# Storing a convolution's blocks from ScalarE instead of from SyncE in an eight-core encoder kernel

## The chip, the cores and the metric

The kernel runs on the 8 cores of one Trainium2 chip. Each core has a tensor engine (PE), a vector engine (DVE), a scalar engine (ACT), GpSimd (POOL) and SyncE (SP), which here only issues transfers. The transfers of one core run on its 16 DMA engines. The cores share the work by tokens and don't talk to each other. The time is that of the slowest core, in microseconds (us) of one execution on the chip: a median of 1171.61 us over 3 runs (1170.99 to 1171.93).

## The reference, cut to what matters

Two layers of a streaming encoder: sliding-window attention, then a Conformer convolution module. The change lies in the second.

```python
def conv_tail(u_padded, g, w_dw, b_dw, ln_g, ln_b, w_out):
    c = lax.conv_general_dilated(u_padded, w_dw[:, None, :], window_strides=(1,), padding='VALID',
                                 feature_group_count=CONV_CH, ...)      # depthwise, width 31
    c = layer_norm(c + b_dw, ln_g, ln_b)                                # over the 2048 channels
    return (jax.nn.silu(c) * jax.nn.silu(g)) @ w_out

# layer 2:  a, b, g = split(x @ conv_w_in, 3);  u = a * sigmoid(b)
#           x <- layer_norm(ALPHA * x + conv_tail(u, g, ...))
```

Each core computes 1024 tokens of the prompt and two short streams. It needs every channel of the convolution's result c before it can normalise a token.

## The kernel before, in words

The stages follow each other. Attention, its output projection and the first layer norm fill the span up to some 588 us. Then come 16 rounds, one for each tile of 128 channels, `ct` 0 to 15, up to some 997 us. Then the layer norm, the gate and the last projection run in 9 tiles of tokens.

**A round.** PE's order is written out in `conv_order`. In round `ct` PE projects x to parts a, b and g of channel tile `ct` (L745, weights `cw`), each in three ranges of tokens, and between them does the depthwise convolution (L757) of channel tile `ct - 2`, in 4 blocks. Block k belongs to tile k // 4, so round `ct` has blocks 4 (ct - 2) to 4 (ct - 2) + 3. Round 15 has tile 13's four blocks and then tile 14's, and blocks 60 to 63 follow it.

**Weights.** POOL loads `cw` for tile `ct + 2` once PE is done with round `ct` (`load_cw`, L1270; two buffers). These loads and those of the last projection's weights `Wk` (L1274) go through one queue of transfers, q0, in order. In round 2 POOL also asks for `Wk0`, which stands in that queue between the weights of rounds 4 and 5.

**A block of the convolution.** ACT copies the result with its bias into `cst[k % 8]` (L937), then writes its square (L940, signal `c_act`). DVE adds both into running sums (L1172, L1174), after which PE may use that bank again. The block has to change its layout, from phases of time on the partitions to channels on the partitions. This goes through DRAM: `cst` to `cs` (L516, signal `c_st`), then `cs` to `Cn` (L521, signal `c_ld`). DVE reads `Cn` after the last round (L1234) and for its last quarter needs all 16 tiles.

**SP's list.** SP issues one long list in the order written. For each `ct` it waits until u of the tile is ready (`fix_pool`), stores u to DRAM (`us`, L531), waits for that, loads it back in another layout (`Up`, L536), then stores the four blocks of tile `ct - 1` (`results_out`), each after its `c_act`, and loads them back (`results_in`), each after its `c_st`. PE needs the `Up` of tile `ct` in round `ct + 2`. Tiles 13, 14 and 15 come at the end of the list.

Of the kernel before, what the change touches and what calls it, by code (L numbers as in the profile page):

```python
# [165 lines left out]
def build_nc():  # L166
    nc = bass.Bass("TRN2", target_bir_lowering=False)
    pe, act, dve, pool, sp = nc.tensor, nc.scalar, nc.vector, nc.gpsimd, nc.sync
# [33 lines left out]
    cs = [nc.dram_tensor("cs%d" % i, [4, 128, 280], BF, kind="Internal").ap() for i in range(2)]  # L202
# [113 lines left out]
    cst = []  # L316
# [74 lines left out]
    def sem(name):  # L391
        return nc.alloc_semaphore(name=name)
# [16 lines left out]
    c_st = [sem("c_st%d" % i) for i in range(8)]  # L409
    us_st = [sem("us_st%d" % i) for i in range(2)]  # L410
    c_ld = [sem("c_ld%d" % i) for i in range(2)]
# [22 lines left out]
    e_pool, conv_pe, c_act, s1_dve, s2_dve = (sem(x) for x in ("e_pool", "conv_pe", "c_act", "s1_dve", "s2_dve"))  # L434
# [34 lines left out]
    def sync_engine():  # L469
# [40 lines left out]
        def results_out(ct):  # L510
            for b in range(4):
                sp.wait_ge(c_act, 4 * ct + b + 1)
                if ct >= 2 and b == 0:
                    sp.wait_ge(c_ld[ct % 2], 64 * (ct // 2))
                k = (4 * ct + b) % 8
                sp.dma_start(out=cs[ct % 2][b], in_=cst[k][:]).then_inc(c_st[k], 16)  # L516

        def results_in(ct):
            for b in range(4):
                sp.wait_ge(c_st[(4 * ct + b) % 8], 16 * (ct // 2 + 1))  # L520
                sp.dma_start(out=Cn[32 * b:32 * b + 32, ct, :, :],  # L521
                             in_=cs[ct % 2][b].rearrange("(s c) t -> c s t", s=4)).then_inc(c_ld[ct % 2], 16)
# [3 lines left out]
        for ct in range(16):  # L526
            sp.wait_ge(fix_pool, ct + 1)
            if ct >= 2:
                sp.wait_ge(up_ld[(ct - 2) % 3], 16 * ((ct - 2) // 3 + 1))
            for b in range(4):  # L530
                sp.dma_start(out=us[ct % 2].rearrange("(s c) b t -> b c s t", s=4)[b],  # L531
                             in_=Ust[ct % 2][32 * b:32 * b + 32, :, :]).then_inc(us_st[ct % 2], 16)
            sp.wait_ge(us_st[ct % 2], 64 * (ct // 2 + 1))
            if ct >= 3:
                sp.wait_ge(conv_pe, 4 * (ct - 2))
            sp.dma_start(out=Up[ct % 3][:], in_=us[ct % 2]).then_inc(up_ld[ct % 3], 16)  # L536
            if 1 <= ct < 14:
                results_out(ct - 1)
                results_in(ct - 1)
        results_out(13)  # L540
        results_in(13)
        results_out(14)
        results_out(15)
# [293 lines left out]
    def scalar_engine():  # L837
# [5 lines left out]
        for ev in EV:  # L843
# [22 lines left out]
            elif ev[0] == "score":  # L866
                k = ev[1]
# [11 lines left out]
            elif ev[0] == "value" and ev[2]:  # L879
                k = ev[1]  # L880
# [52 lines left out]
        def depthwise_out(k):  # L933
            act.wait_ge(conv_pe, k + 1)
            if k >= 8:
                act.wait_ge(c_st[k % 8], 16 * (k // 8))
            act.activation(out=cst[k % 8][:], in_=pc[k % 2][:, 0:NC], func=AF.Identity, bias=bpoly[:, k:k + 1], scale=1.0)  # L937
            if k >= 2:
                act.wait_ge(s2_dve, k)
            act.activation(out=sq[k % 2][:], in_=pc[k % 2][:, 0:NC], func=AF.Square, bias=bpoly[:, k:k + 1],  # L940
                           scale=1.0).then_inc(c_act, 1)

        for ct in range(16):
            for part, r in conv_order(ct):
                if part == "b":
                    half_tanh(ct, r)
                elif part == "g":
                    gate(ct, r)
                    if ct == 0 and r == 0:
                        x1_cast(8)  # L950
                    if ct == 0 and r == 1:
                        x1_evac(8)
                elif part == "c":
                    depthwise_out(r)
                elif part == "u":
                    act.wait_ge(ut_pe, r + 1)
                    act.activation(out=ut_sb[:, 512 * r:512 * r + 512], in_=pU[:, 512 * r:512 * r + 512], func=AF.Copy,
                                   scale=0.5).then_inc(ut_act, 1)
        for b in range(4):
            depthwise_out(60 + b)  # L960
# [316 lines left out]
    def gpsimd_engine():  # L1277
# [127 lines left out]
        for n in range(8):  # L1405
# [4 lines left out]
            if n == 0:  # L1410
                pool.wait_ge(lnb_ld, 16)
            pool.tensor_tensor(out=x32e[n % 3][0:m, :], in0=x32e[n % 3][0:m, :], in1=lnBe[0:m, :],
                               op=OP.add).then_inc(ne_pool, 1)

    sync_engine()
    tensor_engine()
    scalar_engine()
    vector_engine()
    gpsimd_engine()
# [118 lines left out]
```

## Time and profile before

| what | value |
|---|---|
| median of 3 runs | 1171.61 us |
| the profiled execution: its time, its span | 1173.5 us, 1172.5 us |
| spans of the cores 0 to 7 | 1170.8, 1167.6, 1172.5, 1168.2, 1169.9, 1165.3, 1169.0, 1166.6 us |
| busy share of the span | PE 94%, DVE 51%, ACT 37%, POOL 30% |
| the queues' share of 16 DMA engines | q0 (POOL's) 44.8%, q1 (SP's) 17.4% |

The profile is of core 2, the slowest. Its numbers are of one execution, which took 1.9 us more than the median. In rows of a timeline an "SPq" row is the issue of a transfer, not its run. A row that merges several gives the first one's start and the time up to the last one's end.

### The profile page before, as it was taken

To read this page: it belongs to the slowest core of one execution; us is meant where nothing else is said; L and a number is where in the kernel's file an instruction comes from. 1 tells how busy PE (TensorE), PEld (TensorE's weight loads), DVE (VectorE), ACT (ScalarE), POOL (GpSimd) and SP (SyncE) were. 2 spreads that over 40 slices of the span, in tenths; PEclk is the share of its full clock that TensorE was granted. 3 is DMA by queue.
4 is the path that set the end of the run, shared out by engine and by line. 5 is a ranking of instruction groups with operands and counts; after the bars stand their busy time and mean duration, and the time that the engine had idled before them with its cause. 6 is when DMAs were issued, how large, how long until landed. Compare 5 with 4: busy or idle time off the path is not lost.

```text
span 1172.5 us, 20706 instructions; the slowest of 8 cores (1165.3 to 1172.5 us)
## 1 busy us (share of the span) xinstructions
PE 1105.3 (94%) x7111; PEld 624.3 (53%) x7168; DVE 595.4 (51%) x1120; ACT 436.2 (37%) x916; POOL 348.6 (30%) x315
## 2 busy tenths in 40 slices
PE   3999999999999999999999999999999998569996
PEld 1544444445555654444566666666666665324442
DVE  1411566667878527777303323222222336279996
ACT  1311565656555312222212222222222224357773
POOL 2211111112322330000024433333344445116565
PEclk9999999999999999999999999999999999769998
DMA  9996454094555396336267998666667775952333
GB/s 141 160 156 103 68 73 61 14 143 60 88 73 73 91 180 153 144 144 137 82 85 101 161 124 134 110 97 94 100 99 108 108 115 110 178 163 108 118 115 146
DMA packets 103153, 132.40 MB, mean 113 GB/s; under 512 B 5294, under 2 KB 92078, under 8 KB 97998
## 3 DMA queue, kind: packets, MB, share of 16 engines
q0 software_dynamic: 66448, 69.54, 44.8%
q1 hardware_dynamic: 36604, 61.54, 17.4%
q8 instruction: 60, 0.98, 0.3%
q14 instruction: 41, 0.34, 0.1%
HBM read 172.03 MB, written 29.70 MB: 172 GB/s over the span
## 4 chain that ended last, share of the span: by engine, by line
PE 78%; DMA 9%; DVE 6%; issue 4%; ACT 1%; POOL 0%; DVEq 0%; SPq 0%; ACTq 0%; POOLq 0%
PE psA L614 24%; PE pC L728 10%; PE pa L745 10%; PE pg L745 9%; PE pb L745 9%; PE pc L757 5%; DMA W<-waout 3%; PE pE L832 2%; DMA cw<-cwin 2%; DMA xb<-xcat 2%; PE pS L632 2%; DMA cs<-cst 2%; DVE x32e L1028 2%; PE pOD L650 2%; DVE zt L1234 1%
## 5 line engine op out<-in xcount | busy, mean ns | idle before, releaser
L614 PE MATMUL psA<-W,B 128*128 128x512 bf16 x865 | 200.2, 382 | 10.6 <-DMA W<-wina 6.4
L614 PEld LDWEIGHTS psA<-W,B 128*128 128x128 bf16 x896 | 83.9, 98 | 109.7 <-issue 17.7
L1344 POOL TENSOR_TENSOR E<-cmask,wpolys 128x1152 bf16<-128x1152 bf16 x64 | 133.8, 2121 | 3.0 <-PE pc L757 2.7
L745 PE MATMUL pa<-x1T,cw 128*128 128x368 bf16 (+1 forms) x768 | 127.5, 319 | 0.6 <-DMA cw<-cwin 0.3
L614 PE MATMUL psA<-B,W 128*128 128x368 bf16 x768 | 126.0, 320 | 0.0
L745 PE MATMUL pb<-x1T,cw 128*128 128x368 bf16 (+1 forms) x768 | 125.8, 317 | 0.0
L745 PE MATMUL pg<-x1T,cw 128*128 128x368 bf16 (+1 forms) x768 | 125.5, 317 | 0.0
L832 PE MATMUL pE<-Wk,G 128*128 128x512 bf16 x438 | 98.9, 385 | 2.6 <-DVE x32e L1028 2.0
L745 PEld LDWEIGHTS pa<-x1T,cw 128*128 128x128 bf16 x768 | 75.1, 98 | 44.0 <-issue 1.1
L745 PEld LDWEIGHTS pb<-x1T,cw 128*128 128x128 bf16 x768 | 74.7, 97 | 42.3
L614 PEld LDWEIGHTS psA<-B,W 128*128 128x128 bf16 x768 | 72.2, 98 | 46.9 <-issue 6.3
L745 PEld LDWEIGHTS pg<-x1T,cw 128*128 128x128 bf16 x768 | 74.7, 97 | 41.5
L1136 DVE RECIPROCAL rD<-Dsb 128x256 f32<-128x256 f32 (+1 forms) x56 | 91.0, 1624 | 10.2 <-DVE Dsb L1125 10.1
L1172 DVE SCALAR_TENSOR_TENSOR S<-pc,consts_sb,S 128x280 f32<-128x280 f32 x64 | 32.6, 509 | 116.3 <-ACT sq L940 115.8
L925 ACT ACTIVATE sig<-pb 128x368 f32<-128x368 f32 (+1 forms) x48 | 22.7, 472 | 168.2 <-PE pb L745 168.2
L757 PE MATMUL pc<-Up,E 128*128 128x280 bf16 x576 | 79.1, 282 | 3.1 <-DVE S L1172 2.9
L1303 POOL CAST t<-t 128x512 bf16<-128x512 f32 x46 | 28.2, 616 | 173.5 <-DVE t L1097 173.5
L1158 DVE SCALAR_TENSOR_TENSOR Ust<-sig,pa 128x368 bf16<-128x368 f32 x32 | 17.2, 538 | 122.2 <-ACT sig L925 122.2
L832 PEld LDWEIGHTS pE<-Wk,G 128*128 128x128 bf16 x448 | 44.0, 99 | 57.9 <-issue 7.2
L875 ACT ACTIVATE P<-pS,consts_sb 128x256 bf16<-128x256 f32 (+1 forms) x152 | 69.7, 458 | 10.4 <-PE pS L632 9.1
L1309 POOL TENSOR_TENSOR B<-tg,B 128x368 bf16<-128x368 f32 x48 | 42.3, 882 | 103.8 <-DVE tg L1114 103.7
L1174 DVE TENSOR_TENSOR S<-S,sq 128x280 f32<-128x280 f32 x64 | 73.0, 1141 | 0.0
(152 smaller groups left out, 1491.6 us busy)
## 6 DMA issues: line engine op xcount, KB each, us to landing
cw<-cwin POOLq DMA_DIRECT2D x16, 1536.0 KB, 18.4
W<-wina POOLq DMA_DIRECT2D x20, 1024.0 KB, 17.9
x32c<-xcat SPq DMA_DIRECT2D x9, 1024.0 KB, 6.1
x1s<-x32c SPq DMA_DIRECT2D x9, 1024.0 KB, 3.8
x32e<-x1s SPq DMA_DIRECT2D x8, 1024.0 KB, 5.0
y_p<-x32e SPq DMA_DIRECT2D x8, 1024.0 KB, 3.9
xb<-xcat POOLq DMA_DIRECT2D x10, 512.0 KB, 27.1
us<-Ust SPq DMA_DIRECT2D x64, 72.0 KB, 8.4
```

The source lines that it names most:

```text
L614: ins = pe.matmul(psA[c % 2][:, 0:cols], lhsT=lhsT(kk), rhs=rhs(kk), start=(kk == 0), stop=(kk == 15))
L728: ins = pe.matmul(pC[(g + 2) % 6][0:m, :], lhsT=B2[:, kk, c0:c0 + m], rhs=W[:, kk, :], start=(kk == 0), stop=(kk == 15))
L745: ins = pe.matmul(phases(p[it % 2], n), lhsT=cw[ct % 2][:, kk, col * 128:(col + 1) * 128], rhs=x1T[:, kk, :, t0:t0 + n], start=(kk == 0), ...
L757: ins = pe.matmul(pc[k % 2][:, 0:NC], lhsT=E4[k % NE][:, 4 * (8 - j):4 * (8 - j) + 4, :], rhs=Up[ct % 3][:, b, j:j + NC], start=(j == 0), ...
L832: ins = pe.matmul(pE[cg][0:m, :], lhsT=h_tile(kk), rhs=Wk[kk][:, cg * 512:(cg + 1) * 512], start=(kk == 0), stop=(kk == 15))
L875: act.activation(out=P1[k % 2][:, h * n4:(h + 1) * n4], in_=pS[u % 3][:, 0:n4], func=AF.Exp, bias=kmA[:, bcol:bcol + 1], scale=0.125)
L1136: dve.reciprocal(out=rD[:, 0:n4], in_=Dsb[:, 0:n4]).then_inc(rcp_dve, 1)
L1172: dve.scalar_tensor_tensor(out=S1[:], in0=pc[k % 2][:, 0:NC], scalar=bpoly[:, k:k + 1], in1=S1[:], op0=OP.add, op1=OP.add).then_inc(s1_dve, 1)
L1174: dve.tensor_tensor(out=S2[:], in0=S2[:], in1=sq[k % 2][:], op=OP.add).then_inc(s2_dve, 1)
L1303: pool.tensor_copy(out=t16[r % 4][:], in_=t32[r % 2][:]).then_inc(q16_pool, 1)
L1309: pool.tensor_tensor(out=att, in0=tg[m % 2][:, 0:n], in1=att, op=OP.mult).then_inc(gated_pool, 1)
L1344: pool.tensor_tensor(out=E4[k % NE][:], in0=cmask[:].unsqueeze(1).broadcast_to([128, 36, 32]), in1=wpoly[:, k, :].unsqueeze(2).broadcast_t ...
```

## The change

ACT issues the store of blocks 0 to 55 (tiles 0 to 13) itself, right behind its square. It first waits for its own `c_act`, and for each tile's first block also for `c_ld` of the tile two before, as SP did. SP no longer has those 56 stores in its list and keeps those of tiles 14 and 15.

```diff
@@ sync_engine @@
             sp.dma_start(out=Up[ct % 3][:], in_=us[ct % 2]).then_inc(up_ld[ct % 3], 16)
             if 1 <= ct < 14:
-                results_out(ct - 1)
                 results_in(ct - 1)
-        results_out(13)
         results_in(13)
         results_out(14)
         results_out(15)
@@ scalar_engine, depthwise_out(k) @@
             act.activation(out=sq[k % 2][:], in_=pc[k % 2][:, 0:NC], func=AF.Square, bias=bpoly[:, k:k + 1],
                            scale=1.0).then_inc(c_act, 1)
+            if k < 56:
+                act.wait_ge(c_act, k + 1)
+                if k >= 8 and k % 4 == 0:
+                    act.wait_ge(c_ld[k // 4 % 2], 64 * (k // 8))
+                act.dma_start(out=cs[k // 4 % 2][k % 4], in_=cst[k % 8][:]).then_inc(c_st[k % 8], 16)
```

SP's list from the `Up` load of tile 2 (issued at 650 us) to that of tile 3, before. A row is a transfer by line, target and source; "waits" are the semaphores in front of it.

```order
L536 DMA Up_136<-us 128x1152 [waits us_st0]
L516 DMA cs<-cst_122 128x280 [waits c_act]
L516 DMA cs<-cst_123 128x280 [waits c_act]
L516 DMA cs<-cst_124 128x280 [waits c_act]
L516 DMA cs<-cst_125 128x280 [waits c_act]
L521 DMA Cn<-cs 32x4x280 [waits c_st4]
L521 DMA Cn<-cs 32x4x280 [waits c_st5]
L521 DMA Cn<-cs 32x4x280 [waits c_st6]
L521 DMA Cn<-cs 32x4x280 [waits c_st7]
L531 DMA us<-Ust_116 32x4x288 [waits fix_pool,up_ld1]
L531 DMA us<-Ust_116 32x4x288 x3
L536 DMA Up_134<-us 128x1152 [waits us_st1,conv_pe]
```

The same stretch of SP's list now:

```order
L536 DMA Up_136<-us 128x1152 [waits us_st0]
L521 DMA Cn<-cs 32x4x280 [waits c_st4]
L521 DMA Cn<-cs 32x4x280 [waits c_st5]
L521 DMA Cn<-cs 32x4x280 [waits c_st6]
L521 DMA Cn<-cs 32x4x280 [waits c_st7]
L531 DMA us<-Ust_116 32x4x288 [waits fix_pool,up_ld1]
L531 DMA us<-Ust_116 32x4x288 x3
L536 DMA Up_134<-us 128x1152 [waits us_st1,conv_pe]
```

The four stores of tile 1 are gone from between the `Up` load of tile 2 and the four loads of tile 1; these still wait for the stores' landing.

ACT's list in round 15, blocks 53 to 56, before:

```order
L937 ACTIVATE cst5_123<-pc1,consts_sb_53 128x280
L940 ACTIVATE sq1_99<-pc1,consts_sb_53 128x280
L925 ACTIVATE sig1_140<-pb1 128x352
L931 ACTIVATE G4_109<-pg1 128x4x92
L931 ACTIVATE G4_109<-pg0 128x4x92
L931 ACTIVATE G4_109<-pg1 128x4x88
L937 ACTIVATE cst6_124<-pc0,consts_sb_53 128x280
L940 ACTIVATE sq0_98<-pc0,consts_sb_53 128x280
L937 ACTIVATE cst7_125<-pc1,consts_sb_53 128x280
L940 ACTIVATE sq1_99<-pc1,consts_sb_53 128x280
```

The same stretch now, with the waits:

```order
L935 ACTIVATE cst5_123<-pc1,consts_sb_53 128x280 [waits conv_pe,c_st5]
L938 ACTIVATE sq1_99<-pc1,consts_sb_53 128x280 [waits s2_dve]
L944 DMA cs1<-cst5_123 128x280 [waits c_act]
L923 ACTIVATE sig1_140<-pb1 128x352 [waits b_pe,u_dve]
L929 ACTIVATE G4_109<-pg1 128x4x92 [waits g_pe]
L929 ACTIVATE G4_109<-pg0 128x4x92 [waits g_pe]
L929 ACTIVATE G4_109<-pg1 128x4x88 [waits g_pe]
L935 ACTIVATE cst6_124<-pc0,consts_sb_53 128x280 [waits conv_pe,c_st6]
L938 ACTIVATE sq0_98<-pc0,consts_sb_53 128x280 [waits s2_dve]
L944 DMA cs1<-cst6_124 128x280 [waits c_act]
L935 ACTIVATE cst7_125<-pc1,consts_sb_53 128x280 [waits conv_pe,c_st7]
```

Each pair of steps on a block now has a wait and the issue of a transfer behind it, ahead of ACT's next work. Blocks 54 and 55 are the only ones of the 56 that follow each other directly.

## Rows read from the trace of the kernel before

**Rows 1.** The page, section 4: the chain's shares of the span

```profile
PE 78%; DMA 9%; DVE 6%; issue 4%; ACT 1%; POOL 0%; DVEq 0%; SPq 0%; ACTq 0%; POOLq 0%
```

**Rows 2.** The chain of waits around round 5's start: start us, us, what

```profile
664.33 25.80 DMA cw<-cwin
690.13 0.25 issue
690.38 2.65 PE pa L745 x16
```

**Rows 3.** PE's waits in total, 600 to 980 us: us, times, longest us

```profile
PE pa L745 <- DMA cw<-cwin: 0.3, 1, 0.3
```

**Rows 4.** The chain at the end of the rounds

```profile
994.96 21.46 DMA cs<-cst
...
1016.88 5.87 DMA Cn<-cs
```

**Rows 5.** The timeline of SP, 636 to 700 us: start us, us, queue line, transfer, count

```profile
650.60 12.01 SPq L516 DMA_DIRECT2D cs<-cst  x4
665.93 11.13 SPq L521 DMA_DIRECT2D Cn<-cs  x4
677.21 2.74 SPq L531 DMA_DIRECT2D us<-Ust  x4
689.14 0.34 SPq L536 DMA_DIRECT2D Up<-us  x1
689.62 1.87 SPq L516 DMA_DIRECT2D cs<-cst  x4
```

**Rows 6.** The timeline of ACT in round 4: the squares of blocks 8 and 11

```profile
670.23 0.49 ACT L940 ACTIVATE sq<-pc,consts_sb 128x280 f32<-128x280 f32 x1
...
688.21 0.49 ACT L940 ACTIVATE sq<-pc,consts_sb 128x280 f32<-128x280 f32 x1
```

**Rows 7.** Transfers issued at 650.3 to 663 us: count, KB each, median us to landing

```profile
cs<-cst SPq DMA_DIRECT2D x4, 70.0 KB, 16.6
```

**Rows 8.** Transfers at 629.6 to 631.7 us, one store alone: packets, MB, share of 16 engines

```profile
q1 hardware_dynamic: 144, 0.07, 12.1%
...
cs<-cst SPq DMA_DIRECT2D x1, 70.0 KB, 1.9
```

**Rows 9.** Transfers at 970.9 to 973.8 us, one `Up` load alone

```profile
q1 hardware_dynamic: 144, 0.29, 38.2%
```

**Rows 10.** Stretches: us, busy us (count) by engine, granted clock, DMA share, GB/s

```profile
664.00:690.00 26.00, 26.00 (x178) 17.05 (x176) 7.81 (x14) 6.07 (x14) 10.39 (x8) 1.00 0.95 140
984.00:987.00 3.00, 2.44 (x22) 1.91 (x20) 2.90 (x3) 2.07 (x5) 3.00 (x3) 1.00 0.45 81
987.00:1016.00 29.00, 21.96 (x116) 14.15 (x115) 11.43 (x24) 15.63 (x34) 3.80 (x4) 0.88 0.95 143
```

**Rows 11.** The same, of the last 5 us before the weights land

```profile
685.00:690.00 5.00, 5.00 (x36) 3.25 (x34) 1.65 (x6) 1.34 (x3) 0.29 (x1) 1.00 0.51 88
```

**Rows 12.** Block stores in the whole trace: ns min/median/max of one issue

```profile
L516 SPq DMA_DIRECT2D cs<-cst x64: 319/328/1155, 621.2 to 996.5; - x64
```

**Rows 13.** The timeline of ACT in round 15: square of 54, copy of 55

```profile
980.66 0.49 ACT L940 ACTIVATE sq<-pc,consts_sb 128x280 f32<-128x280 f32 x1
981.35 0.49 ACT L937 ACTIVATE cst<-pc,consts_sb 128x280 bf16<-128x280 f32 x1 [0.20 <-PE pc L757]
```

**Rows 14.** The timeline of DVE beside it: sums of blocks 54 and 55

```profile
981.76 0.93 DVE L1174 TENSOR_TENSOR S<-S,sq 128x280 f32<-128x280 f32 x1
982.81 0.51 DVE L1172 SCALAR_TENSOR_TENSOR S<-pc,consts_sb,S 128x280 f32<-128x280 f32 x1
```

**Rows 15.** The timeline of SP at the end of the rounds

```profile
979.36 3.26 SPq L516 DMA_DIRECT2D cs<-cst  x4
983.90 2.07 SPq L521 DMA_DIRECT2D Cn<-cs  x4
986.12 10.74 SPq L516 DMA_DIRECT2D cs<-cst  x8
```

**Rows 16.** The timeline of POOL there: the last two large weight loads

```profile
986.90 1.61 POOL L1274 DMA_DIRECT2D Wk<-cwout  x2
```

## The prediction, made before the changed kernel ran

> **What bounds the kernel now.** I read the chain of waits first. PE holds 78% of it and transfers 9% [rows 1], so the question is where in the 16 rounds, and right behind them, a transfer stands in the chain, since the change only moves transfers and what issues them. It does so in two places.
>
> The first is the start of round 5. The chain goes through the load of its weights, issued at 664.33 us and landed 25.80 us later, at 690.13, and 0.25 us after that PE goes on [rows 2]. PE had worked all of this time on round 4 and waited only 0.3 us [rows 3]. So the stall costs nothing yet, but there is no slack either: each us by which this load lands later is a us of PE, and nothing in the following rounds gives it back, as this is PE's only wait for a transfer between 600 and 980 us [rows 3]. The load shares the 16 DMA engines with `Wk0`, which stands ahead of it in the queue, and with SP's transfers: the engines' share is 0.95 over 664 to 690 us [rows 10].
>
> The second is the end of the rounds. The store of block 62 takes 21.46 us, and the last load into `Cn` behind it 5.87 us [rows 4]. The reader is to see in [rows 10] that from 987 to 1016 us the engines' share is 0.95 again: POOL has asked for two large pieces of `Wk` at 986.90 [rows 16], and the small transfers run between them.
>
> **What SP's list does in the crowded stretch.** Before the change the list itself holds transfers back. Tile 1's four stores take 16.6 us each to land [rows 7] where one alone takes 1.9 [rows 8]. Its four loads are therefore issued from 665.93 to 677.06, tile 3's u is stored from 677.21, its `Up` load goes at 689.14 and tile 2's four stores only from 689.62 [rows 5], though ACT had finished the first of those blocks at 670.72 and the fourth at 688.70 [rows 6]. That delay harms nobody: PE needs the `Up` of tile 3 in round 5 behind its first projections, and tile 2's results only after the last round. But it keeps that traffic behind the landing at 690.13.
>
> **The change, part by part.**
>
> *SP's issues.* 56 issues of 0.33 us [rows 12] leave SP, 18 us in all. In a quiet round SP waits for the landing of the fourth store before it loads the fourth block, and that store can't start before ACT's square in either kernel. I count 0, with 0 and -0.5 as the bounds.
>
> *ACT's issues.* They are added to ACT, with a wait for ACT's own signal: 56 times some 0.4 us, 22 us on an engine that is 37% busy. Behind each wait stand ACT's next tanh or gate, and PE needs those two ranges later in its double buffers. The narrow place is block 54. Its square ends at 981.15 and the copy of 55 starts at 981.35 [rows 13]; with an issue of 0.33 and some 0.1 for the wait it starts at 981.6, and its signal comes at 982.5 instead of 982.2. DVE is then still in the second sum of 54, until 982.69, and takes up 55 at 982.81 [rows 14]. So 0.25 us is hidden and 0.5 would just be. The bound above comes from the longest issue, 1.155 us [rows 12]: 1.155 + 0.1 - 0.2 is 1.05 us later, of which 0.5 is hidden, so +0.5. Below it is 0. I take 0.
>
> *The crowded stretch.* Now ACT stores block 8 at 670.8, block 9 at 676.8, block 10 at 682.9 and block 11 at 688.7, beside SP's queue. Tile 1's stores no longer line up behind each other and SP's `Up` load, so tile 1's last store lands at 668 to 670 rather than 676.7 (an estimate: issued at 662.3, the end of the four issues in [rows 5], with 6 to 8 us of crowding instead of the 16.6 of [rows 7]). SP's loads of tile 1, tile 3's u and its `Up` load all come some 7 to 8 us sooner: u stored from 669.5, `Up` at 681. So before 690 the engines get in addition blocks 8 to 10, tile 3's `Up` and two of tile 2's loads. Alone, a store costs 12.1% of 2.1 us, or 0.25 us of all 16 engines [rows 8], an `Up` load 38.2% of 2.9 us, or 1.1 us [rows 9]; a block's load has the same 70 KB, so I price it as a store. The sum is 5 x 0.25 + 1.1 = 2.4 us, and with block 11 and a third load 2.9. At the other end, the engines' share falls to 0.51 in the last 5 us [rows 11], which leaves 2.5 us of room if the additions could all fall there, and the effect would be 0. They can't quite: the load has landed when its slowest engine is done, and an engine that is still busy at 689 has no room. The bounds are -0.3 (the wait of [rows 3] goes) and +2.9, and I take +2.0, near the row prices, since most of the additions are issued before 685.
>
> The Trainium skill says (DMA: Bandwidth & Descriptors, section "Issuing engines are not separate DMA queues") that transfers started by several engines run on the same 16 engines and interleave, so that using several only saves the sequencer's time. By that rule alone the crowded stretch would come out at 0 and the sum at -0.5. Its section on queues and rings says that each DMA engine takes turns between the rows of queues that have work. The second speaks for the +2.0, as a queue of ACT's own would get turns that SP's single one did not; [rows 7] beside [rows 8] fit it, since stores of one queue wait for each other.
>
> *The end of the rounds.* Before, SP stored tile 13's blocks from 979.36, loaded them from 983.90, and could issue block 56 only at 986.12 [rows 15], 0.8 us before the large loads were asked for. Now blocks 52 and 53 are in DRAM long before and their loads go at 979.4; blocks 54 and 55 are stored at 981.2 and 982.6 as before; block 56 goes at some 984.7, behind the last of these loads, and 57 before 986, a little ahead of now. Four transfers of 0.25 us thus move forward into a time in which the engines' share is 0.45 [rows 10]. Some half of their 1.0 us would have run behind 987, so I count -0.5. Blocks 58 to 63 are bound by ACT's signals in both kernels, and the last ones land only when the large loads are through. The bounds: +0.5 if the order of the last loads turns out worse, and -2.0 if the last load into `Cn` also takes half of its 5.87 us [rows 4].
>
> **The sum.** 0 + 0 + 2.0 - 0.5 = +1.5 us. The profiled execution took 1173.5 us, so 1175.0 of that kind; it lies 1.9 above the median of the runs, which gives 1173.1 for the median. The bounds add up to -2.8 and +3.9, which is 1168.8 to 1175.5.
>
> **The rivals.**
>
> *The additions fit into the gaps.* Cores 1, 3, 5 and 7 would show no change in any case, as their spans are 4 to 7 us shorter than core 2's. If on core 2 the slowest engine has room too, only the end counts: -0.5 us, 1171.1, between 0 and -1. For it speaks the 0.51 of [rows 11], against it the 0.95 of [rows 10].
>
> *The end gains more.* With blocks 56 and 57 gone before the large loads start, block 58, which is issued 1.2 us behind them, finds its queue empty; if one block (3.6 us, the 21.46 us of [rows 4] over the 6 stores that crowd there) moves ahead of the large loads' end, the chain is 3 to 4 us shorter, 1168.1. Against it: the engines are full from 987 to 1016 us [rows 10], and moving the order of a full queue shortens nothing.
>
> *A third queue takes more of the turns.* In the crowded stretch the additions are not 2.4 us of work, but ACT's stores take turns from the weights all along from block 4 on, and the weights land 4 to 5 us later than now. It decides from 690.4 us on, where PE waits. With -0.5 at the end it is +4, 1175.6. For it speaks that PE has no slack there [rows 2]; against it that 4 us is above what the row prices add up to.
>
> **How the numbers follow.** Forecast 0.45, fits into the gaps 0.27, the end gains more 0.13, third queue 0.15. About 0.2% (2.3 us) can be told from no change by a measurement: faster is below 1169.3 and slower above 1173.9. The forecast's own range is 1171.6 to 1175.0, a third of it above that line. Faster: 0.13 + 0.01 = 0.14. Same: 0.30 + 0.26 = 0.56. Slower: 0.15 + 0.15 = 0.30. The range from 1169.5 to 1175.8 holds the forecast, the gaps and half of each outer case.
>
> **What would show it.** Right: core 2's load of round 5's weights takes 27 to 29 us instead of 25.8, PE waits some 2 us for it, tile 3's `Up` load is issued near 681 us, and the engines' share over 664 to 690 us is near 1. The store of block 56 is issued before 985 us plus that shift. ACT's issues take 0.3 to 0.4 us and no wait of PE for ACT or DVE grows. Wrong: the weights still land within 26 us; or the stretch from the last store's issue to DVE's start on `Cn`, which the two transfers of [rows 4] make up, changes by more than 2 us; or PE waits for DVE between blocks 54 and 57 longer than now.

## The result, and the profile after

The changed kernel took 1174.08 us (median of 22 runs) against 1171.78 us for the kernel before (22 runs). The ratio is 1.002, with a 95% interval of 1.0012 to 1.0028. That is 2.3 us or 0.2% slower, and 1.0 us above the predicted 1173.1, within the range. Here and below a median is over all runs, while ratios and averages over cores leave out the runs in which some cores had a lower granted clock and took over 1% longer. The profiled execution took 1174.24 us; its spans by core are 1161.8, 1168.2, 1163.7, 1169.8, 1161.6, 1169.6, 1163.1 and 1173.2 us. Core 7 is the slowest. The average core does not lose time: in e6 below, the changed kernel again, the eight cores average 1167.2 us (9 runs) against 1167.7 in the kernel before beside it (31 runs). The fastest core of a run averages 1162.0 against 1164.0, the slowest 1172.9 against 1170.7. The cores are further apart, and the time is that of the last.

The page of core 7, section 4 (the chain's shares of the span, as in [rows 1]):

```profile
PE 81%; DMA 6%; DVE 6%; issue 4%; ACT 1%; POOL 0%; DVEq 0%; ACTq 0%; POOLq 0%; SPq 0%
```

Transfers hold less of the chain and PE more, though the kernel is slower. Both places of the prediction have to be read for that. First the start of round 5 on core 7, the chain of waits (start us, us, what), to be set beside [rows 2]:

```profile
663.90 29.75 DMA cw<-cwin
693.66 0.25 issue
693.90 4.88 PE pa L743 x16
698.78 2.49 PE pb L743 x16
```

The load takes 29.75 us instead of 25.80. The line below it is the second half of the loss: the 16 matmuls behind the wait last 4.88 us where they lasted 2.65, and the next 16 last 2.49 again. PE's waits between 600 and 1002 us on this core (us, times, longest), beside the 0.3 of [rows 3]:

```profile
PE pa L743 <- DMA cw<-cwin: 4.3, 1, 4.3
PE pc L755 <- DVE S L1175: 2.9, 6, 0.8
```

And stretches of core 7 (us, busy us by engine, granted clock, DMA share, GB/s):

```profile
686.00:692.00 6.00, 3.62 (x27) 2.34 (x24) 1.65 (x6) 1.81 (x4) 1.99 (x3) 0.97 1.01 176
692.00:697.00 5.00, 3.10 (x11) 1.53 (x12) 0.00 (x0) 0.00 (x0) 5.00 (x3) 0.50 0.91 78
697.00:700.00 3.00, 3.00 (x16) 1.64 (x15) 0.00 (x0) 0.00 (x0) 3.00 (x4) 0.76 1.08 107
700.00:705.00 5.00, 5.00 (x37) 3.30 (x35) 1.40 (x3) 1.41 (x4) 0.16 (x2) 1.00 1.16 183
```

PE stood still from 689.6 to 693.9 us. The granted clock is 0.50 from 692 to 697 us, which is 1.2 GHz, the lower of its two levels, and full again from 700 us. So round 5 cost 4.3 us of waiting and 2.4 us of slow matmuls, 6.7 us in all, 6.2 more than on core 2 before.

What SP's list did there, its timeline, beside [rows 5]:

```profile
651.83 20.75 SPq L521 DMA_DIRECT2D Cn<-cs  x4
672.74 2.52 SPq L531 DMA_DIRECT2D us<-Ust  x4
686.46 0.34 SPq L536 DMA_DIRECT2D Up<-us  x1
686.90 7.30 SPq L521 DMA_DIRECT2D Cn<-cs  x4
```

Against core 2 before, tile 3's u is stored 4.5 us sooner and its `Up` load goes 2.7 us sooner than in [rows 5], and tile 2's loads now follow it at 686.90 instead of 693.81. The queues in the stretch in which round 5's weights load (packets, MB, share of the 16 engines), before, 664 to 690 us of core 2:

```profile
q0 software_dynamic: 2384, 2.82, 79.0%
q1 hardware_dynamic: 1575, 0.79, 15.7%
```

and after, 664 to 694 us of core 7, where q10 is ACT's queue:

```profile
q0 software_dynamic: 2464, 3.02, 78.5%
q1 hardware_dynamic: 1654, 1.05, 17.9%
q10 hardware_dynamic: 777, 0.38, 5.1%
```

The small transfers that ran before the weights had landed grew from 0.79 to 1.43 MB. In engine time that is 15.7% of 26 us, or 4.1 us, against 23.0% of 30 us, or 6.9 us. But the second stretch is 4 us longer, and part of the 2.8 us between them ran in those 4 us. In the same 26 us, 664 to 690, core 7 has:

```profile
q0 software_dynamic: 2373, 2.95, 85.8%
q1 hardware_dynamic: 1209, 0.76, 15.2%
q10 hardware_dynamic: 633, 0.31, 4.9%
```

Here the small transfers take 20.1%, or 5.2 us, which is 1.1 more than before. The load's own queue q0 moved more in it than before, not less, 2.95 against 2.82 MB. It still had less than 0.1 MB left, and these took until 693.66. So a second part of the loss is older than this stretch: at 664 us there were 3.02 MB of q0 to come instead of 2.82. At the rate of the kernel before (2.82 MB in 79.0% of 26 us) the 0.20 MB are an estimated 1.5 us of engine time. That leaves some 1.4 of the 3.95 us to no row shown here.

One core against another is a thin comparison, so here is the same load as the mean of the eight cores, from issue to landing: 24.1 and 23.8 us in two executions of the kernel before, 26.6 and 27.3 us in two of the changed kernel.

Second, the end of the rounds on core 7, beside [rows 4]:

```profile
1002.29 17.07 DMA cs<-cst
1019.42 4.07 DMA Cn<-cs
```

From the last block store's issue to the last landing in `Cn` it is 21.2 us, where core 2 had 26.2 before. The slowest core thus got 5.0 us of the 6.2 back here. As a mean of the eight cores, the stretch is 23.4 and 22.5 us in two executions of the kernel before and 19.9 and 20.3 in two of the changed kernel.

ACT's issues (ns min/median/max) and the narrow place, blocks 54 and 55 on ACT, beside [rows 13]:

```profile
L944 ACTq DMA_DIRECT2D cs<-cst x56: 326/326/374, 617.1 to 988.4; - x56
```

```profile
986.42 0.49 ACT L938 ACTIVATE sq<-pc,consts_sb 128x280 f32<-128x280 f32 x1
986.98 0.33 ACTq L944 DMA_DIRECT2D cs<-cst  x1
987.46 0.49 ACT L935 ACTIVATE cst<-pc,consts_sb 128x280 bf16<-128x280 f32 x1 [0.56 <-PE pc L755]
```

The copy starts 0.55 us behind the square's end instead of 0.20. PE's wait for DVE is 2.9 us in six times in this kernel, the longest 0.8, and the kernel before has the same row, so the issues delay nobody.

### The profile page after: what moved, and what is told of

Read it like the earlier page. It is cut to its first block, busy times and chain, and to the rows that moved or that the text cites. A ratio compares the mean times of both kernels' runs of the same rounds, so it can differ in the third digit from the quotient of the medians.

```text
span 1173.2 us, 20763 instructions; the slowest of 8 cores (1161.6 to 1173.2 us)
## 1 busy us (share of the span) xinstructions
PE 1110.6 (95%) x7168; PEld 623.9 (53%) x7168; DVE 592.8 (51%) x1120; ACT 436.6 (37%) x916; POOL 348.3 (30%) x315
## 4 chain that ended last, share of the span: by engine, by line
PE 81%; DMA 6%; DVE 6%; issue 4%; ACT 1%; POOL 0%; DVEq 0%; ACTq 0%; POOLq 0%; SPq 0%
PE psA L612 27%; PE pC L726 11%; PE pa L743 10%; PE pg L743 9%; PE pb L743 9%; PE pc L755 5%; DMA cw<-cwin 3%; PE pE L830 2%; DMA xb<-xcat 2%; PE pS L630 2%; DVE x32e L1031 2%; PE pOD L648 2%; DMA cs<-cst 1%; DVE zt L1237 1%; PE psQ L690 1%
## 5 line engine op out<-in xcount | busy, mean ns | idle before, releaser
L612 PE MATMUL psA<-W,B 128*128 128x512 bf16 x896 | 205.9, 383 | 7.3 <-DMA W<-wina 5.8
L923 ACT ACTIVATE sig<-pb 128x368 f32<-128x368 f32 (+1 forms) x48 | 22.7, 473 | 174.6 <-PE pb L743 174.6
L1161 DVE SCALAR_TENSOR_TENSOR Ust<-sig,pa 128x368 bf16<-128x368 f32 x32 | 17.2, 537 | 128.9 <-ACT sig L923 128.9
## 6 DMA issues: line engine op xcount, KB each, us to landing
W<-wina POOLq DMA_DIRECT2D x20, 1024.0 KB, 15.7
```

The lines of the kernel that those rows point to most:

```text
L612: ins = pe.matmul(psA[c % 2][:, 0:cols], lhsT=lhsT(kk), rhs=rhs(kk), start=(kk == 0), stop=(kk == 15))
```

## The experiments

They ran in three groups of four, each group on one chip beside 33 to 35 runs of the kernel before. That kernel's median was 1168.46 us for e1 to e4, 1171.59 us for e5 to e8 and 1169.12 us for e9 to e12. The first and third groups ran on the same chip, whose weights load faster than the other's. So times are compared as ratios within a group, and waits between the chips with care. PE starts to wait once the load of round 5's weights takes more than 25.5 us (core 7: 29.75 us and a wait of 4.3; e10's core 4: 26.86 and 1.4), so a load can grow on the faster chip without a wait. "The rounds" below are counted from POOL's issue of tile 4's weights, at 637.53 us on core 2 of the kernel before, to the last block store's issue; without any wait this is 358.5 us on every core of every kernel here.

### Which tiles lose the time: e1 and e2

Theory A says that round 5's weights are late because traffic of tiles 1 to 3 moved ahead of them. Its rival, theory B, says that ScalarE's issues and waits cost the time. Both kernels make the set of tiles that ScalarE stores a constant.

```diff
+ACT_TILES = tuple(range(4, 14))      # e1;  tuple(range(0, 4)) in e2
-                results_out(ct - 1)
+                if ct - 1 not in ACT_TILES:
+                    results_out(ct - 1)
...
-            if k < 56:
+            if k // 4 in ACT_TILES:
```

> ScalarE stores tiles 4 to 13 itself, SyncE still stores tiles 0 to 3, so the crowded stretch ahead of round 5 is that of the kernel before. Theory A (the loss is round 5's weights, landed late because SyncE's and ScalarE's traffic of tiles 1 to 3 moved ahead of them): PE's wait for them is back at 0 to 0.5 us on every core and the 2.3 us of loss are gone, 1171.8 or less. If the end of the rounds is shorter by itself (last store's issue to the last landing in Cn: 18 to 23 us instead of 21 to 26), it is 3 to 4 us faster than before, 1168; if that end was only shorter because cores were shifted against their neighbours by the wait, it is 1171 to 1172. Theory B (ScalarE's issues or the waits for its own signal cost the time): it stays at 1173 to 1174, as 40 of the 56 are there.

Measured: ratio 1.0001 (0.9991 to 1.0010), 1168.72 us. No core waits for weights; that load takes 20.4 to 24.3 us. The 40 stores that ScalarE issues here cost nothing that shows, so B falls. The further gain of 3 to 4 us did not come. The average core is 0.7 us faster than in the kernel before (1164.3 against 1165.0), the slowest is not.

> ScalarE stores tiles 0 to 3 only. Theory A: all of the wait in round 5 is there (2 to 4 us on the slowest cores, and the projection behind it at half the granted clock), and none of what the change does at the end of the rounds except by a shift between the cores: 1174 to 1177. Theory B: 16 of 56 issues, so under 1 us of loss, 1172.4.

Measured: ratio 1.0009 (1.0000 to 1.0018), 1168.87 us. The slowest core, 2, in the chain and in a stretch behind it:

```profile
662.85 28.13 DMA cw<-cwin
690.99 0.25 issue
691.23 4.13 PE pa L748 x16
```

```profile
690.00:695.00 5.00, 3.77 (x15) 2.00 (x16) 0.00 (x0) 0.00 (x0) 4.97 (x4) 0.66 0.86 85
```

Its wait is 2.7 us, core 1 has 2.5 and core 3 has 0.2; the others have none. The wait and the slow matmuls are there with 16 of the 56 stores, as A says. The time is up less than A's 1174 to 1177 asked for: those figures took the wrong chip's level, and against 1168.46 the rise is 0.4 us by the medians and 1 us by the ratio, whose interval just touches 1. This execution is the slowest of its 11, so its waits are no measure of the usual run.

### Taking the large load out of the way: e3, e4 and e12

`Wk0` stands in POOL's queue ahead of round 5's weights. Here its five blocks are asked for in five rounds.

```diff
-                if ct == 2:
-                    load_cout(0, Wk0[:], 0, 5)
+                if 2 <= ct < 7:
+                    load_cout(0, Wk0[:, ct - 2:ct - 1, :], ct - 2, ct - 1)
...
-                        pe.wait_ge(co_ld[(0, 5, 8, 11, 14).index(kk)], 16)
+                        pe.wait_ge(co_ld[(0, 5, 8, 11, 14).index(kk)], 80 if kk == 0 else 16)
```

> The kernel before, but Wk0 (the last projection's first five weight blocks) is loaded in five pieces, one in each of rounds 2 to 6, instead of all in round 2 ahead of round 5's weights. Theory A: the weights of every round land at least 2 us before they are needed; before, the wait was 0 to 0.5 us, so the time changes by -0.5 to 0: 1171.5. If the queue was not what held round 5's weights, nothing changes in their 22 to 26 us.

Measured: ratio 1.0000 (0.9990 to 1.0010). Round 5's weights take 16.4 to 18.8 us, where e1 on the same chip had 20.4 to 24.3. The kernel before had next to no wait to lose, so the time stays.

> The changed kernel with the same five pieces. Theory A: no wait for weights in any round, so what is left is only what the change does elsewhere. With an end of the rounds that is shorter by itself: 1167 to 1169, faster than before. With an end that was shorter only through the shift between neighbours: 1171 to 1172. Theory B (issues on ScalarE): still 2 us slower than e3_split_before.

Measured: ratio 0.9995 (0.9986 to 1.0004), 1167.97 us. The same load takes 16.0 to 19.6 us and no core waits.

> e4_split_after once more, beside these: with round 5's weights out of the way only the part of the change at the end of the rounds is left. e7 gave 0.999 for it and e4 0.9995: 0.999 to 0.9995 here. If the end's gain was an accident of one chip, 1.000.

Measured: ratio 0.9997 (0.9987 to 1.0007). With five pieces the changed kernel is level with the kernel before, in two groups, and no core waits. Both groups ran on the chip with the faster loads, where the changed kernel itself did not run; e2, which has its transfers up to round 5, has 1.0009 there. So the wait in round 5 is removed by moving `Wk0`, but that the whole 0.2% of the other chip would go is not measured. Whether a gain of 0.3 to 0.6 us is left can't be told from none by the slowest core; the average core is 1.1 and 0.9 us faster in e4 and e12 than in the kernel before.

### The two kernels again: e5 and e6

> The kernel before itself, for a profile beside those of the experiments. On every core the rounds last 358.5 us from round 3's weights' issue to the last block store, with at most 0.5 us of wait for round 5's weights. If the shorter end of the rounds belongs to the change, the time from the last block store's issue to the last landing in Cn is 21 to 26 us here as in the first profile; if it is a matter of the chip or of the cores' shift, it is 17 to 22 us as in e1 to e4.

Measured: ratio 0.9996 (0.9985 to 1.0008). No core waits. From the last block store to the last landing in `Cn` the cores take 19.7 to 26.9 us, 22.5 on average.

> The changed kernel again, for its ratio and profile beside the others. Theory A (round 5's weights): 2 to 4 us of wait on the slowest cores and 1.002 of the time before, as in the first comparison, so some 2 us above e1_late_tiles and e4_split_after.

Measured: ratio 1.0020 (1.0011 to 1.0030), 1174.54 us, as the first time. Cores 3, 4 and 7 wait for 4.3, 5.1 and 3.8 us and are the slowest three. The line of core 4 in PE's waits:

```profile
PE pa L743 <- DMA cw<-cwin: 5.1, 1, 5.1
```

Each execution has other cores among the slow ones, so a maximum over eight cores is what the time is.

### The end of the rounds by itself: e7

```diff
+ACT_TILES = (13,)
```

> ScalarE stores tile 13 alone; nothing else differs from the kernel before. This is the change's part at the end of the rounds by itself. If it has the gain that was forecast, -0.5 us (1168.0 where the kernel before has 1168.5); if blocks 56 and 57 ahead of the large loads let a whole store slip in before them, -3 us; if the end's length is only a matter of how the cores stand against each other, no change.

Measured: ratio 0.9990 (0.9981 to 0.9999), 1170.66 us against 1171.59. This part gains 0.9 us on this chip, and the average core gains 1.0 (1166.7 against 1167.7). e1, e4 and e12 contain it too; their average cores gain 0.7 to 1.1 us, their times 0 to 0.6. SP's timeline on core 1, beside [rows 15]:

```profile
979.03 5.70 SPq L522 DMA_DIRECT2D Cn<-cs  x4
984.88 11.69 SPq L517 DMA_DIRECT2D cs<-cst  x8
```

The two loads of blocks 52 and 53 go at once, and block 56 is stored at 984.88 instead of 986.12, before the large loads are asked for at 986.59. The stretch up to `Cn`'s last landing is 22.0 us on average over the cores, against 22.5 in e5, a difference smaller than that between the two executions of the kernel before (23.4 and 22.5).

### How much of the moved work counts: e9, e10 and e11

Theory V says that the wait follows the work moved ahead of the weights. Theory Q says that it follows from a second queue that takes turns from the weights while it has work.

```diff
+ACT_TILES = (1,)      # e9;  (2,) in e10
```

> ScalarE stores tile 1 alone (blocks 4 to 7, in round 3). SyncE's list then moves on sooner: tile 3's u is stored at 672 instead of 677 us and its Up load goes near 687, but tile 2's stores stay behind it. Theory V (what counts is the work moved ahead of round 5's weights): a little of tile 3's Up load moves ahead, 0.5 to 1 us of engine time, so a wait of 0.5 to 1.5 us and 0 to +1 us of time. Theory Q (a second queue takes turns from the weights while it has work): four of eight block stores have it, so half of the wait of e6, 2 us, and +1.5 us.

Measured: ratio 1.0002 (0.9993 to 1.0012). No core waits; round 5's weights take 20.9 to 24.5 us. Neither theory has its wait. But both gave it as if the load had no slack, and on this chip it has: e1, whose transfers up to round 5 are those of the kernel before, has 20.4 to 24.3 us.

> ScalarE stores tile 2 alone (blocks 8 to 11, in round 4, due from 670.8 to 688.7 us); all that SyncE does up to 689 us stays as before. Theory V: three stores of 0.25 us move ahead of the weights, 0.75 us, so a wait of 0.8 to 1.2 us on the slowest cores and +0.5 to +1 us of time. Theory Q: three or four stores in a queue of their own, a wait of 2 us and +1.5 us or more.

Measured: ratio 1.0001 (0.9991 to 1.0011). Core 2 waits 0.9 and core 4 1.4 us, and no other. The chain of core 4:

```profile
661.21 26.86 DMA cw<-cwin
688.06 0.25 issue
688.31 2.65 PE pa L748 x16
```

The matmuls behind the wait are not slow. Core 7 is nearly as late without a wait (1166.8 us against 1167.3), and the time shows nothing. The wait has the size that V gives for three stores, but by way of a load that grew by more than V's 0.75 us, as the table below shows.

e11 is the changed kernel with one number changed in SP's list.

```diff
-                sp.wait_ge(conv_pe, 4 * (ct - 2))
+                sp.wait_ge(conv_pe, 12 if ct == 3 else 4 * (ct - 2))
```

> The changed kernel, but SyncE holds tile 3's Up load, and with it tile 2's block loads, until the convolution of block 11 is done (687.5 us), as late as before the change. ScalarE's queue is as in the changed kernel. Theory V: of the 2.4 us moved ahead, 1.1 (Up) and 0.5 (two loads) go back, so the wait of 4 to 5 us falls to 1 to 2.5 and the time to that of before or up to 1 us above. Theory Q: the wait stays at 3 us or more, +2 us.

Measured: ratio 1.0008 (0.9996 to 1.0019), so no loss can be told from none. Core 4 waits 2.6 and core 3 1.1 us, the others none:

```profile
663.14 28.02 DMA cw<-cwin
691.16 0.25 issue
691.41 4.21 PE pa L743 x16
```

The wait lies at V's upper end and below Q's 3 us. The changed kernel itself did not run on this chip, but e2 has its transfers up to round 5, with waits of 2.7 and 2.5 us. And the edit holds back next to nothing. `Up` of tile 3 goes 23.4 us behind the issue of round 5's weights on every core here. In e2 it goes after 20.6 to 24.6 us, 22.3 on average, and in e1, with no early store moved, after 21.1. So e11 is nearly the changed kernel again and does not tell V from Q.

The length of the load itself tells more than the wait. These are means of the eight cores of one execution each, all on the same chip; two executions of one kernel differed by 0.4 and 0.7 us above.

| run | stores on ScalarE up to round 5 | load of round 5's weights, us | above e1, us | V's price of the work moved, us |
|---|---|---|---|---|
| e1 | none | 21.7 | | |
| e9 | tile 1 | 22.9 | 1.2 | 0.5 to 1 |
| e10 | tile 2 | 23.9 | 2.2 | 0.75 |
| e11 | tiles 0 to 3, `Up` held 1 us | 24.6 | 2.9 | 0.8 |
| e2 | tiles 0 to 3 | 25.8 | 4.1 | 2.4 to 2.9 |

The load grows by more than V's price in every row, and by nearly three times as much in e10. V's price for e2 is too high besides: it has 1.1 us for `Up`, which is no sooner there than in e1. Q's 2 us for e10 and 3 us for e11 are closer. So that the early traffic makes the load late is shown; that it does so by its engine time alone is not, and a share lost to the second queue stays open.

### What the wait costs

For the 14 cores with a wait of 1 us or more, the rounds' length above 358.5 us stands beside PE's wait:

| kernel, core | wait, us | rounds longer by, us | first 16 matmuls behind it, us |
|---|---|---|---|
| e6, 2 | 1.0 | 1.2 | 2.65 |
| changed kernel, 3 | 1.1 | 1.3 | 2.65 |
| e11, 3 | 1.1 | 1.3 | 2.65 |
| e10, 4 | 1.4 | 1.6 | 2.65 |
| e6, 5 | 1.8 | 1.9 | 2.65 |
| changed kernel, 1 | 2.2 | 4.0 | 4.32 |
| e2, 1 | 2.5 | 4.1 | 4.10 |
| e11, 4 | 2.6 | 4.3 | 4.21 |
| e2, 2 | 2.7 | 4.3 | 4.13 |
| changed kernel, 5 | 3.4 | 5.0 | 4.10 |
| e6, 7 | 3.8 | 6.8 | 5.06 |
| changed kernel, 7 | 4.3 | 6.7 | 4.88 |
| e6, 3 | 4.3 | 6.2 | 4.30 |
| e6, 4 | 5.1 | 6.9 | 4.33 |

The five shorter waits cost themselves and 0.2 us. Each of the longer ones costs 1.6 to 3.0 us more, and the 16 matmuls behind it take 4.10 to 5.06 us instead of 2.65, with a granted clock of 0.50 where a stretch is shown above.

### A version that might beat both: e8

DVE waits 16.1 us for `Cn` in the kernel before. e8 is e3 with two of the three large loads behind the rounds asked for only when `Cn` is complete. For the third that is as before, but it now goes ahead of the gate's first product instead of behind it.

```diff
+        for i in range(2):
+            pool.wait_ge(c_ld[i], 512)
         load_cout(3, Wk9[:, 3:6, :], 11, 14)
+        load_cout(4, Wk9[:, 6:8, :], 14, 16)
...
-        for i in range(2):
-            pool.wait_ge(c_ld[i], 512)
-        load_cout(4, Wk9[:, 6:8, :], 14, 16)
```

> Not a part of the change: e3_split_before, and of the two large loads behind the rounds only the first stays where it is; the second (blocks 11 to 13 of Wk) and the third (14, 15) are asked for when Cn is complete, ahead of the gate's first product. If the block stores and loads land late because the two large loads fill the engines, Cn is complete 8 to 12 us sooner and DVE's wait of 16 us shrinks to 4 to 8, and the time falls by 5 to 10 us unless PE then waits for blocks 11 to 15 (some 16 us of engines' time from about 1004 us on, so until 1022 to 1030; the last piece now lands at about 1040). If the store's landing is bound by its own latency instead, nothing is gained and PE's wait costs 5 us.

Measured: ratio 1.0014 (1.0005 to 1.0023), so slower. DVE's wait fell to 5.4 us and the last landing in `Cn` came 12.1 to 15.2 us behind the last store instead of 20 to 27. But the loads asked for at 1011 us shared the engines with the last stage's first rows and landed in 25 and 31 us, at 1036.6 and 1043.4. The chain of core 4, and PE's waits from 1000 to 1060 us:

```profile
1011.96 31.43 DMA Wk<-cwout
1043.39 0.14 issue
1043.53 2.31 PE pE L822 x5
```

```profile
PE pE L822 <- DMA Wk<-cwout: 13.2, 2, 10.6
PE pE L822 <- POOL G L1399: 12.2, 1, 12.2
```

I had the last piece landing by 1030, from the engines' time alone and without the four transfers of 1 MB that SP asks for in the same place. It was a wait exchanged for another.

## Why the prediction held, and where its terms did not

The direction, the place and the range came out. The number did so by luck: on the slowest core one term of the sum was some 4 us too small and another some 4.5 us too small the other way. One of the prediction's own signs of being wrong came too, since the stretch from the last store's issue to DVE's start on `Cn` changed by 5.0 us, where 2 was the limit.

*SP's issues, 0.* Never measured alone; in e1, where 40 of them are gone, the ratio is 1.0001.

*ACT's issues, 0.* Right. The issue takes 0.326 us against the 0.33 assumed; the copy of block 55 came 0.35 us later rather than 0.25, within the 0.5 that DVE hides, and PE's wait for DVE is unchanged. e1 shows the same for 40 issues.

*The crowded stretch, +2.0.* The place and the direction were right: with the early stores back on SP (e1) or the large load away (e4) no core waits, and e2 has the wait with 16 stores. The steps of the estimate were met with different exactness. Tile 3's `Up` load went at 686.46, not near 681, since tile 1's last store landed at 672.2 and the stores of u still took up to 11.7 us. Even that looks sooner only beside core 2, the latest of its eight: behind the issue of round 5's weights it went after 22.8 us on average in the kernel before (20.5 to 24.8) and after 22.7 in the changed kernel. Its 1.1 us of the 2.4 were not moved.

The load was 29.75 us, above the 27 to 29 given as a sign, and PE waited 4.3 us, above the forecast of 2.0 and its bound of 2.9. The step that failed beside it is the price: the estimate set the delay of the weights equal to the engine time that the moved transfers take when they run alone. In the stretch that both kernels have, 664 to 690 us, the small transfers took only 1.1 us more, not 2.4, but the load was 3.95 us longer. Some of the difference, an estimated 1.5 us, lay in the queue ahead of the load by 664 us, which the estimate has no term for; e10 shows the same gap between price and delay, and its cause is open.

And the step that was missing altogether is the clock: [rows 2] shows 16 matmuls in 2.65 us behind a wait of 0.33, and after a wait of 4.3 they took 4.88 with the granted clock at 0.50. The term was +2.0 and measured +6.2 us between the slowest cores of the two profiles (rounds of 365.2 against 359.0 us). That wait and clock together account for it: 4.3 + 2.4, less the 0.5 of before.

*The end of the rounds, -0.5.* The part that tile 13 makes is -0.9 us (e7), with the block times of the forecast. In the changed kernel block 56 went at 991.28, 0.6 us sooner for its place in the rounds (they stand 5.7 us later there than in [rows 15]), not 1.4. And the slowest core got 5.0 us back, not 0.5. e7 accounts for about one of them. The rest I can only argue: a core that has waited comes some 4 to 6 us behind its neighbour to the large loads, so that they collide less. For it speaks e2, in which tile 13 is still SP's: cores 0 to 3, which hold all the waits, take 17.2 to 21.1 us for this stretch, 18.9 on average, cores 4 to 7 take 20.3 to 22.3, on average 21.3, and e9 on the same chip without any wait 21.5. That is one execution, and e9 is at one end of a spread: e10, which also leaves tile 13 on SP, has 20.4 on average with two short waits. Over the six profiles, e8 aside, in which tile 13 is SP's, on both chips together, the 11 pairs of cores (0 and 1, 2 and 3 and so on) that issue their last store less than 1.5 us apart take 22.6 us for the stretch on average, and the 10 pairs 2 us or more apart take 20.4. That fits, but other pairings (0 and 2, 1 and 3) give 22.1 and 20.9, so it is not shown that it is the neighbour that counts, and what of the memory the cores share was not measured.

*The sum.* +1.5 forecast, +2.3 measured by the medians. As a mean of the eight cores over two profiles of each kernel, the rounds are 2.5 us longer and the stretch behind them 2.8 us shorter. For the slowest cores of the two profiles it is +6.2 in the rounds, -5.0 at their end and -0.5 in all that lies around, +0.7 together; one pair of executions is no measure of the change, though, as the slowest core is another in each run. The sum was also built on core 2 alone. The rival of the gaps took it as certain that cores 1, 3, 5 and 7 would show no change; in the profile of the changed kernel these are the four that wait, 2.2, 1.1, 3.4 and 4.3 us, and core 2 does not.

*The rivals.* The gaps did not take the additions, as the engines' share on core 7 shows beside [rows 10, 11]; it rose from 0.95 to 1.06 (the shares are sums of packet times, and can pass 1), and in the last 5 us before 690 from 0.51 to 1.11:

```profile
664.00:690.00 26.00, 25.62 (x175) 16.79 (x173) 7.80 (x14) 6.18 (x14) 10.30 (x8) 1.00 1.06 156
685.00:690.00 5.00, 4.62 (x33) 2.98 (x31) 1.65 (x6) 1.63 (x4) 0.29 (x1) 1.00 1.11 172
```

In the last 4 us of its own load, 690 to 694, core 7 has 0.73. SP's waiting list had been keeping small transfers behind a load that PE needed. The Trainium skill (DMA: Bandwidth & Descriptors, "Issuing engines are not separate DMA queues") has several issuing engines save only the sequencer's time, by which nothing would have been lost; e5 and e6 differ from that, and the measurement decides. Its other half, that all of them share the same 16 engines, agrees with the longer weight load, 29.75 against 25.80 us. The rival of the third queue had the weights 4 to 5 us later, which is near the 3.95 that was seen, and the load of e10 lies nearer to its price than to the forecast's; its mechanism is neither shown nor ruled out. The rival of a shorter end had 3 to 4 us and the slowest core gained 5.0; whether by the reason that it named is not known.

## What to carry to other kernels

Before a transfer is issued sooner or from another engine, look at which load the compute engine waits for next and how much slack it has; in a stretch where the transfer engines are full, a late small store is cover for a critical large load, and e4 shows that the large load can be moved out of the way instead of the store. Price a new wait of the tensor engine with what stands behind it, too: here the waits of 2.2 to 5.1 us each brought 1.6 to 3.0 us more. Where the time is that of the slowest of eight cores, look at the average core too: here it gained a little while the slowest lost 2 us. And a last stage whose loads fill the engines is judged as a whole: e8 took some 10 us off one wait and put it on another.

## What was not expected

The granted clock: one wait of 4.3 us in a stage in which PE had otherwise been busy without a gap brought it to 0.50 from 692 to 697 us, while waits of 1.0 to 1.8 us left the matmuls behind them as they were. ScalarE's issue of a transfer takes 0.326 us with little spread (at most 0.374), while SP's went up to 1.155 us in [rows 12].
